# The last expert matrix of a turn by column halves, and the transposes behind the loop with it

## The chip, the cores and the metric

The kernel runs on one core of one Trainium2 chip. The metric is device time of one execution in microseconds (us). Engines: TensorE (PE, its weight loads as PEld), VectorE (DVE), ScalarE (ACT), GpSimd (POOL) and SyncE (SP), whose queue issues the weight loads.

## The reference

Two transformer blocks on 256 tokens of width 1024, all float32, one after the other:

```python
u = rms_norm(h, norm1_gain);  proj = u @ w_in                     # block 1
h = h + concat(gla(...), gqa(...)) @ w_out
h = h + hier_moe(rms_norm(h, norm2_gain), ...)                    # 64 experts, 2 for each token
x = rms_norm(h, final_gain)
h = rms_norm_2(x, g_pre_mix);  proj = h @ w_in_2                  # block 2: 1024 x 3072
...                                                               # block attention, retention,
...                                                               # cross attention, feed-forward

def run_block(xb, e):                                             # one expert
    return (silu(xb @ w_gate[e]) * (xb @ w_up[e])) @ w_down[e]    # 1024 -> 512 -> 1024
```

A token's two expert outputs are weighted by its gates and summed. All 64 experts are needed, and each has three matrices of 2 MB.

## The kernel before, in words

The expert loop has 16 turns of four experts (q = 0 to 3). The twelve matrices of a turn come in the order gate, up, down for each q and go through a ring of six slots (`slot`, RING = 6); SP issues a load when the unit six earlier is done (`moe_slot_free`). With the inputs given one round of 16 turns does. In a turn:

- `gather` picks the tokens of the next four experts, up to 32 for each, by a product of x with a selection matrix, in two halves of 512 columns (banks 2 and 3); ACT and DVE scale them into `xg` (L1628, L2156).
- `hidden` (L1100) makes gate and up products with four column tiles of 32 side by side; each of its 32 matmuls is 128 columns wide.
- ACT takes silu of the gate (L1648), DVE multiplies it by up (L2179) and transposes the result into `hT` (L2184).
- `down` (L1129) multiplies hT by the down matrix: 16 matmuls 256 columns wide, bank 6 or 7. ACT (L1654) and DVE (L2190) copy two pieces each, 32 x 256, into `y_batch`.
- Four products with `sel_gateT` (L1164) put the 128 rows of y_batch back on the tokens, weighted by the gates: token tile t = 0 with both column halves, then t = 1, in banks 0 to 3. DVE adds each to x (L2199), counted in the semaphore `moe_xadd`.
- `memory_rows` (L1115) does a share of the second block's products for cross attention.

For q = 3, PE's order is: gate, first half gather, up, second half gather, down, the four combining products. A float32 matmul counts as two instructions in the profile, a transpose as one.

The last down matrix of the last turn is loaded in two halves (`last_load`, L478 and L479). A partition holds four rows of the matrix, 16 KB in a row, so a half is two whole rows of it; `down` waits for the second half in its middle.

Behind the loop PE transposes x (`transposes("pm", ...)`, L678: eight for each token tile), ACT and DVE evict them with a gain (L1500, L1839) into xT, and the first projection, w_in_2 in six units of 512 columns (L1201), takes them: unit 0 with t = 0 and all eight k, then t = 1. The unit's weights arrive in two halves of four k each. The sums of squares (L1488) and the scales follow beside the projection, whose evictions (L1679, L2227) use them. Each engine's queue is written out by hand and runs in order.

Of the kernel before, what the change touches and what calls it, by code (L numbers as in the profile page):

```python
# [9 lines left out]
ALU = mybir.AluOpType  # L10
ACT = mybir.ActivationFunctionType
# [125 lines left out]
def build(nc, t_in, consts, out):  # L137

    c1_at, c2_at = consts["c1_at"], consts["c2_at"]
    with ExitStack() as ctx:  # L140
# [5 lines left out]

        sems, counted = {}, {}
        for signal, stages in (
                ("ss", "n1 mm att n2 fin pm om+pc oc+pf of"),
                ("rstd", "n1 mm gqa att n2 fin pm ret om+pc oc+pf of"),  # L150
# [4 lines left out]
            base = 0  # L155
            for group in stages.split():
                names = group.split("+")
                for i, stage in enumerate(names):
                    counted[f"{stage}_{signal}"] = ("all_" + signal, base + i + 1 - len(names), len(names))
                base += (1 if group == "gqa" else TT) * len(names)  # L160

# [281 lines left out]
        def post_wait(eng, u):  # L443

            eng.wait_ge(*at(f"w2_in{u % POST_RING}", 32 * (u // POST_RING + 1)))

# [4 lines left out]
        def _(sp):  # L451
# [95 lines left out]
            for u, (src, view, signal, value) in enumerate(post):  # L547
# [6 lines left out]
                if isinstance(src, tuple):  # L554
                    for w in range(2):
                        sp.dma_start(dst[:, :, w, :], src[w]).then_inc(S(f"w2_in{u % POST_RING}"), 16)
                else:
                    h = src.shape[1] // 2
                    sp.dma_start(dst[:, 0:h, :], src[:, 0:h, :]).then_inc(S(f"w2_in{u % POST_RING}"), 16)
                    sp.dma_start(dst[:, h:, :], src[:, h:, :]).then_inc(S(f"w2_in{u % POST_RING}"), 16)  # L560
# [110 lines left out]
        def _(pe):  # L671
# [413 lines left out]
            with pe.Fori(0, rounds) as c, pe.Fori(0, NB) as b:  # L1085
# [32 lines left out]
                def down(q):  # L1118
# [3 lines left out]
                    if q >= 2:  # L1122
                        pe.wait_ge(*at("moe_y_a", it * (2 * BATCH) + 2 * q - 2))
                        pe.wait_ge(*at("moe_y_v", it * (2 * BATCH) + 2 * q - 2))
                    for k in range(4):
                        if (q, k) == (BATCH - 1, 2):
                            pe.wait_ge(*at("moe_half", it * 16 + 16))
# [4 lines left out]
                    i.then_inc(S("moe_d"), 1)  # L1132

                pe.wait_ge(*at("moe_xg_a", it + 1))
                for q in range(BATCH):
# [23 lines left out]
                for n in range(4):  # L1159
                    t, half = n // 2, n % 2  # L1160
                    if n < 2:
                        pe.wait_ge(*at("moe_y_a", it * (2 * BATCH) + 2 * BATCH - 1 + half))
                        pe.wait_ge(*at("moe_y_v", it * (2 * BATCH) + 2 * BATCH - 1 + half))
                    pe.matmul(bank[n][:, :], sel_gateT[:, t * P:(t + 1) * P],  # L1164
                              y_batch[:, half * 512:(half + 1) * 512], start=True, stop=True
                              ).then_inc(S("moe_cmb"), 1)

# [17 lines left out]

            for t in range(TT):
                pe.wait_ge(S("moe_xadd"), rounds * (4 * NB) + 2 + 2 * t)
                transposes("pm", x, t, 4 + 2 * t)

            def in2_products():  # L1190

                for u in range(6):
                    post_wait(pe, u)
                    w = unit_of(u)
                    for t in range(TT):
                        if u == 0:
                            wait_T("pm", t)
                        else:
                            pe.wait_ge(*at(f"in2_ev{t}", u))
                        for k in range(KD):  # L1200
                            i = pe.matmul(bank[t][:, :], xT[:, k, t * P:(t + 1) * P], w[:, k, :], start=(k == 0),  # L1201
# [269 lines left out]
        def _(act):  # L1471
# [162 lines left out]
            with act.Fori(0, rounds) as c, act.Fori(0, NB) as b:  # L1634
# [3 lines left out]
                for q in range(BATCH):  # L1638
# [13 lines left out]
                    act.wait_ge(*at("moe_d", it * BATCH + q + 1))  # L1652
                    for m in (0, 2):
                        A(y_batch[TOK * q:TOK * (q + 1), SEQ * m:SEQ * (m + 1)],  # L1654
                          bank[6 + q % 2][TOK * m:TOK * (m + 1), 0:SEQ], ACT.Copy).then_inc(S("moe_y_a"), 1)
                    if q == BATCH - 1:
# [152 lines left out]
        def _(dve):  # L1809
# [351 lines left out]
            with dve.Fori(0, rounds) as c:  # L2161
                with dve.Fori(0, NB) as b:
# [12 lines left out]
                    for q in range(BATCH):  # L2175
# [10 lines left out]
                        if q == BATCH - 1:  # L2186
                            gathered(it + 1)
                        dve.wait_ge(*at("moe_d", it * BATCH + q + 1))
                        for m in (1, 3):
                            V.tensor_copy(y_batch[TOK * q:TOK * (q + 1), SEQ * m:SEQ * (m + 1)],  # L2190
                                          bank[6 + q % 2][TOK * m:TOK * (m + 1), 0:SEQ]).then_inc(S("moe_y_v"), 1)
                        if q == 2:
                            for n, kept in enumerate((kept_v, kept_k)):
                                V.copy_predicated(kept, first_round.bitcast(I32), bank[4][:, n * P:(n + 1) * P])
                    for n in range(4):
# [23 lines left out]

            evac_T("pm", 1)  # L2220
            scaled("fin", x, 6, row_gain[:, 1, :], x, "x_final")
# [350 lines left out]
```

## Time and profile before

| | us |
|---|---|
| median of 3 runs | 1500.99 (1500.38 to 1502.48) |
| span of the profiled execution | 1499.2 |
| time of the profiled execution beside its span | not given on the page |
| PE busy | 1257.3 (84%) |
| DVE busy | 434.2 (29%) |
| ACT busy | 281.8 (19%) |
| bytes moved | 492.98 MB, mean 329 GB/s |

The page divides the span into 40 slices of 37.5 us and gives each engine's busy share as a digit. The expert loop fills the slices with a DMA rate near 429 GB/s. The chain of waits follows the work back from the last instruction to what released it. The timeline lists instructions in order of time: start, duration, engine, line, operation, output and inputs, number of instructions, and in brackets how long the engine was idle before and what released it.

### The profile page before, as it was taken

The page shows a single profiled execution, that of the slowest core. Times are in us where ns is not written, and L with a number is a line of the kernel's source. Part 1 is how long each engine was busy: PE and PEld are TensorE (multiplying, and loading weights), DVE is VectorE, ACT ScalarE, POOL GpSimd, SP SyncE. Part 2 cuts the span into 40 slices and gives each one's busy share as a digit, 9 for nine tenths or more (in the row PEclk, how much of TensorE's full clock was granted, in tenths as well). Part 3 has the DMA queues.
Part 4 walks back from the last instruction along what each step waited for, and adds up shares of the span by engine and source line. Part 5 has one row for each costly group of instructions (what it writes and reads, how often), then busy time and mean ns, then how long its engine had stood idle before and what let it go on. Part 6 is the DMA issues. An engine that isn't in the chain of part 4 may idle for free.

```text
span 1499.2 us, 32856 instructions
## 1 busy us (share of the span) xinstructions
PE 1257.3 (84%) x14578; PEld 920.0 (61%) x14578; DVE 434.2 (29%) x921; ACT 281.8 (19%) x685; POOL 49.1 (3%) x89
## 2 busy tenths in 40 slices
PE   9999968677778777676776777677899999999998
PEld 5555846555556556565565565565655486888854
DVE  1663222122121121221221111212216213466644
ACT  3432211011111111110120111111212212111100
POOL 4101000000000000000000000000100000000000
PEclk9999998899988998998999899988999999999999
DMA  9439999999999999999999999999963352455420
GB/s 345 184 130 355 382 429 429 428 428 430 429 427 428 430 428 427 429 429 428 428 428 429 429 428 428 430 428 428 406 245 113 112 168 72 149 189 168 169 84 28
DMA packets 78525, 492.98 MB, mean 329 GB/s; under 512 B 4844, under 2 KB 28616, under 8 KB 53784
## 3 DMA queue, kind: packets, MB, share of 16 engines
q1 hardware_dynamic: 76560, 486.69, 79.3%
q0 software_dynamic: 1520, 4.91, 1.0%
q10 hardware_dynamic: 408, 0.86, 0.1%
q8 instruction: 27, 0.44, 0.1%
q14 instruction: 10, 0.08, 0.0%
HBM read 491.39 MB, written 1.05 MB: 328 GB/s over the span
## 4 chain that ended last, share of the span: by engine, by line
DMA 53%; PE 44%; DVE 1%; issue 1%; SPq 0%; ACT 0%; POOL 0%; DVEq 0%; POOLq 0%
DMA ring<-in_w_gate_dram 49%; PE bank L1406 7%; PE bank L1100 6%; PE bank L1201 6%; PE bank L784 4%; PE bank L1441 4%; PE bank L698 4%; PE bank L1371 2%; PE bank L722 2%; PE bank L942 2%; DMA ring<-in_w_up_dram 2%; DMA ring<-in_w_down_dram 2%; PE bank L1115 1%; PE bank L1129 1%; PE bank L678 1%
## 5 line engine op out<-in xcount | busy, mean ns | idle before, releaser
L1100 PE MATMUL bank<-ring,big 128*32 128x128 f32 x8192 | 301.7, 309 | 175.9 <-DMA ring<-in_w_gate_dram 113.5
L1100 PEld LDWEIGHTS bank<-ring,big 128*32 128x32 f32 x8192 | 260.3, 124 | 227.2 <-DMA ring<-in_w_gate_dram 86.1
L1129 PE MATMUL bank<-ring,big 128*32 128x256 f32 x2048 | 132.2, 399 | 44.3 <-DMA ring<-in_w_down_dram 43.5
L2179 DVE TENSOR_TENSOR big<-big,bank 128x128 f32<-128x128 f32 x64 | 24.2, 378 | 472.8 <-PE bank L1100 472.8
L1654 ACT ACTIVATE big<-bank 32x256 f32<-32x256 f32 x128 | 47.9, 374 | 446.9 <-PE bank L1129 445.4
L2190 DVE COPY big<-bank 32x256 f32<-32x256 f32 x128 | 54.1, 423 | 227.5 <-PE bank L1129 225.5
L1129 PEld LDWEIGHTS bank<-ring,big 128*32 128x32 f32 x2048 | 67.1, 113 | 85.0 <-issue 33.9
L1201 PE MATMUL bank<-ring,xT 128*128 128x512 f32 x192 | 86.5, 597 | 0.3 <-ACT xT L1500 0.3
L1115 PEld LDWEIGHTS bank<-aux,c 128*128 128x128 f32 x512 | 68.6, 209 | 15.7 <-issue 15.7
L1115 PE MATMUL bank<-aux,c 128*128 x512 | 77.5, 299 | 0.0
L1077 PE MATMUL bank<-big,xn 128*128 128x128 f32 x544 | 72.3, 288 | 0.2 <-DVE big L2127 0.2
L1077 PEld LDWEIGHTS bank<-big,xn 128*128 128x128 f32 x544 | 66.0, 199 | 7.5 <-issue 7.5
L784 PE MATMUL bank<-ring,xT 128*128 128x512 f32 (+1 forms) x160 | 67.5, 562 | 1.1 <-DMA ring<-in_w_in_dram 1.1
L1164 PE MATMUL bank<-big 128*128 128x512 f32 x128 | 58.7, 602 | 10.0 <-DVE big L2190 10.0
L1201 PEld LDWEIGHTS bank<-ring,xT 128*128 128x128 f32 x192 | 34.9, 190 | 38.3 <-issue 38.0
L1648 ACT ACTIVATE big<-bank 128x128 f32<-128x128 f32 x64 | 17.8, 278 | 193.3 <-PE bank L1100 193.1
L591 POOL TENSOR_SCALAR stat<-stat 128x1 f32<-128x1 f32 (+2 forms) x26 | 6.8, 260 | 1424.4 <-ACT mix L1488 960.8
L2199 DVE TENSOR_TENSOR x<-x,bank 128x512 f32<-128x512 f32 x64 | 44.1, 688 | 21.3 <-PE bank L1164 21.3
L1164 PEld LDWEIGHTS bank<-big 128*128 128x128 f32 x128 | 23.0, 189 | 40.2 <-ACT big L1654 21.1
L784 PEld LDWEIGHTS bank<-ring,xT 128*128 128x128 f32 x160 | 28.8, 190 | 25.6 <-issue 22.6
L698 PE MATMUL bank<-ring,xT 128*128 128x512 f32 x96 | 42.2, 592 | 0.0
L1406 PE MATMUL bank<-ring,row_gain 128*128 128x256 f32 x144 | 34.0, 379 | 0.0
(395 smaller groups left out, 1445.6 us busy)
## 6 DMA issues: line engine op xcount, KB each, us to landing
ring<-in_w_gate_dram SPq DMA_DIRECT2D x64, 2048.0 KB, 25.8
ring<-in_w_up_dram SPq DMA_DIRECT2D x64, 2048.0 KB, 27.2
ring<-in_w_down_dram SPq DMA_DIRECT2D x63, 2048.0 KB, 27.1
ring<-in_w_gate_up_dram SPq DMA_DIRECT2D x22, 1024.0 KB, 6.6
ring<-in_w_in_dram SPq DMA_DIRECT2D x14, 1024.0 KB, 16.6
ring<-in_w_down_dram SPq DMA_DIRECT2D x12, 1024.0 KB, 7.0
ring<-in_w_in_dram SPq DMA_DIRECT2D x3, 2048.0 KB, 25.3
ring<-in_w_out_dram SPq DMA_DIRECT2D x2, 2048.0 KB, 18.4
```

The source lines that it names most:

```text
L698: i = pe.matmul(bank[product_bank(name, u, t)][:, 0:n], a, w[:, k, :], start=(k == 0), stop=(k == KD - 1))
L784: i = pe.matmul(bank[t][:, 0:n], xT[:, k, t * P:(t + 1) * P], w[:, k, :], start=(k == 0), stop=(k == KD - 1))
L1077: i = pe.matmul(bank[2 + half][:, (k % 4) * P:(k % 4 + 1) * P], xn[:, t, k * P:(k + 1) * P], sel[:, t, :], start=(t == 0), stop=(t == TT - 1))
L1100: i = pe.matmul(dst[TOK * j:TOK * (j + 1), 0:P], xg[:, k, TOK * q:TOK * (q + 1)], w[:, k, j * P:(j + 1) * P], start=(k == 0), stop=(k == K ...
L1115: i = pe.matmul(bank[4][:, c:c + n], memT[:, k, t * P:(t + 1) * P], weights[k][:, bass.ds(b * n, n)], start=(k == 0), stop=(k == KD - 1))
L1129: i = pe.matmul(bank[6 + q % 2][TOK * m:TOK * (m + 1), 0:SEQ], hT[:, q % 2, TOK * k:TOK * (k + 1)], w[:, k, SEQ * m:SEQ * (m + 1)], start= ...
L1164: pe.matmul(bank[n][:, :], sel_gateT[:, t * P:(t + 1) * P], y_batch[:, half * 512:(half + 1) * 512], start=True, stop=True).then_inc(S("mo ...
L1201: i = pe.matmul(bank[t][:, :], xT[:, k, t * P:(t + 1) * P], w[:, k, :], start=(k == 0), stop=(k == KD - 1))
L1406: j = pe.matmul(gate_up_bank(i, m), left[:, k, :], right[:, k, :, :], start=(first and k == 0), stop=(k == 3), skip_group_check=not first)
L1441: i = pe.matmul(b[:, c], left[:, k, :], right[:, k, c], start=(n == 0 and k == 0), stop=(n == len(DOWN_UNITS) - 1 and k == h - 1))
L1654: A(y_batch[TOK * q:TOK * (q + 1), SEQ * m:SEQ * (m + 1)], bank[6 + q % 2][TOK * m:TOK * (m + 1), 0:SEQ], ACT.Copy).then_inc(S("moe_y_a"), 1)
L2190: V.tensor_copy(y_batch[TOK * q:TOK * (q + 1), SEQ * m:SEQ * (m + 1)], bank[6 + q % 2][TOK * m:TOK * (m + 1), 0:SEQ]).then_inc(S("moe_y_v" ...
```

## The change

The last down matrix of a turn is treated by column halves, in every turn. Its load, in the last turn, brings columns 0 to 511 of all four rows first, then columns 512 to 1023. `last_down(half)` makes 16 matmuls of 128 columns in bank 6 or 7; its evictions are 32 x 128, two for each engine and half. PE's order for q = 3 is now: gate, both half gathers, up, `last_down(0)`, `combine(0)` (column half 0 for both token tiles), `last_down(1)`, `combine(1)`. DVE's order: first half's copies, two additions, second half's copies, two additions.

Behind the loop the transposes come by column halves, half 0 for both token tiles, then half 1. DVE evicts three of the four blocks, ACT the last one, behind both its squares. Unit 0 of the projection runs k = 0 to 3 for t = 0 and t = 1 and then k = 4 to 7, and waits for its second weight half only then (a semaphore `w2_first` of its own for the first).

```diff
             def last_load(expert):
-                dst, h = slot(PRE_UNITS + 2 * RING - 1), SLOT // 2
-                sp.dma_start(dst[:, 0:h], w[:, 0:h]).then_inc(S(f"moe_in{RING - 1}"), 16)
-                sp.dma_start(dst[:, h:], w[:, h:]).then_inc(S("moe_half"), 16)
+                dst = slot(PRE_UNITS + 2 * RING - 1).rearrange("p (k c) -> p k c", k=4)
+                w = w.rearrange("p (k c) -> p k c", k=4)
+                sp.dma_start(dst[:, :, 0:D // 2], w[:, :, 0:D // 2]).then_inc(S(f"moe_in{RING - 1}"), 16)
+                sp.dma_start(dst[:, :, D // 2:], w[:, :, D // 2:]).then_inc(S("moe_half"), 16)
...
+                def last_down(half):
+                    q = BATCH - 1
+                    if half == 0:
+                        arrive("down", q)
+                        pe.wait_ge(*at("moe_hT", it * BATCH + q + 1))
...
+                    else:
+                        pe.wait_ge(*at("moe_half", it * 16 + 16))
...
+                    for k in range(4):
+                        for m in range(4):
+                            c = half * (D // 2) + P * m
+                            i = pe.matmul(bank[6 + half][TOK * m:TOK * (m + 1), SEQ:SEQ + P],
+                                          hT[:, q % 2, TOK * k:TOK * (k + 1)], w[:, k, c:c + P],
+                                          start=(k == 0), stop=(k == 3), tile_position=(0, TOK * m))
+                    i.then_inc(S("moe_d" if half else "moe_dh"), 1)
+
+                def combine(half, tiles):
+                    for t in tiles:
+                        if t == 0:
+                            pe.wait_ge(*at("moe_y_a", it * (2 * BATCH + 2) + 2 * BATCH + 2 * half))
+                            pe.wait_ge(*at("moe_y_v", it * (2 * BATCH + 2) + 2 * BATCH + 2 * half))
+                        pe.matmul(bank[2 * half + t][:, :], sel_gateT[:, t * P:(t + 1) * P],
+                                  y_batch[:, half * 512:(half + 1) * 512], start=True, stop=True
+                                  ).then_inc(S("moe_cmb"), 1)
...
                     if q == 3:
                         pe.wait_ge(*at("moe_xadd", it * 4 + 4))
                         gather(it + 1, 0)
+                        gather(it + 1, 1)
                     hidden("up", q, bank[5], "moe_gu")
...
-                    if q == 3:
-                        gather(it + 1, 1)
-                    down(q)
-                for n in range(4):
-                    t, half = n // 2, n % 2
...
+                    if q < BATCH - 1:
+                        down(q)
+                last_down(0)
+                combine(0, (0, 1))
+                last_down(1)
+                combine(1, (0, 1))
...
-            for t in range(TT):
-                pe.wait_ge(S("moe_xadd"), rounds * (4 * NB) + 2 + 2 * t)
-                transposes("pm", x, t, 4 + 2 * t)
+            def pm_transposes(half):
+                for t in range(TT):
+                    pe.wait_ge(S("moe_xadd"), rounds * (4 * NB) + 1 + 2 * half + t)
+                    for k in range(4 * half, 4 * half + 4):
+                        i = pe.transpose(bank[4 + 2 * t + half][:, (k % 4) * P:(k % 4 + 1) * P], x[:, t, k * P:(k + 1) * P], ident)
+                    i.then_inc(S("pm_tp"), 1)
+            pm_transposes(0)
+            pm_transposes(1)
...
-                    for t in range(TT):
...
+                    for lo, t in (((0, 0), (0, 1), (4, 0), (4, 1)) if u == 0 else ((0, 0), (0, 1))):
...
             for t in range(TT):
-                act.wait_ge(S("moe_xadd"), rounds * (4 * NB) + 2 + 2 * t)
+                act.wait_ge(S("moe_xadd"), rounds * (4 * NB) + 3 + t)
                 square("fin", x, 6, mix, t)
-                evac_T("pm", 1, tiles=(t,))
+            act.wait_ge(*at("pm_tp", 4))
+            for k in range(4):
+                i = A(xT[:, 4 + k, P:2 * P], bank[7][:, k * P:(k + 1) * P], ACT.Copy, scale=col_gain[:, 1, 4 + k:5 + k])
...
+                    last_rows(0)
                     for n in range(4):
-                        t, half = n // 2, n % 2
+                        half, t = n // 2, n % 2
                         xs = x[:, t, half * 512:(half + 1) * 512]
+                        if n == 2:
+                            last_rows(1)
                         dve.wait_ge(*at("moe_cmb", it * 4 + n + 1))
                         V.tensor_tensor(xs, xs, bank[n][:, :], ALU.add).then_inc(S("moe_xadd"), 1)
...
-            evac_T("pm", 1)
+            for n, (half, t) in enumerate(((0, 0), (0, 1), (1, 0))):
```

## Rows read from the trace of the kernel before

**Rows 1.** The page's 40 slices: PE busy in tenths, GB/s moved by DMA.

```profile
PE   9999968677778777676776777677899999999998
...
GB/s 345 184 130 355 382 429 429 428 428 430 429 427 428 430 428 427 429 429 428 428 428 429 429 428 428 430 428 428 406 245 113 112 168 72 149 189 168 169 84 28
```

**Rows 2.** The chain of waits, last turn to projection: start us, us, what.

```profile
1043.55 26.58 DMA ring<-in_w_down_dram
...
1071.30 0.43 DVE big L2190
...
1077.69 13.97 PE bank L1201 x32
```

**Rows 3.** The waits: engine, line, waited for: us in total, times, longest.

```profile
PE bank L1100 <- DMA ring<-in_w_gate_dram: 113.5, 45, 3.1
```

**Rows 4.** The page's instruction groups and DMA issues.

```profile
L1648 ACT ACTIVATE big<-bank 128x128 f32<-128x128 f32 x64 | 17.8, 278 | 193.3 <-PE bank L1100 193.1
...
ring<-in_w_up_dram SPq DMA_DIRECT2D x64, 2048.0 KB, 27.2
```

**Rows 5.** The timeline of PE and its weight loads, end of the last turn.

```profile
1062.12 2.05 PE L1077 MATMUL bank<-big,xn 128*128 128x128 f32 x16
...
1065.13 1.96 PE L1100 MATMUL bank<-ring,big 128*32 128x128 f32 x64 [0.96 <-DMA ring<-in_w_up_dram]
...
1067.01 2.05 PE L1077 MATMUL bank<-big,xn 128*128 128x128 f32 x16
...
1068.99 2.24 PE L1129 MATMUL bank<-ring,big 128*32 128x256 f32 x32
...
1070.16 0.59 PEld L1129 LDWEIGHTS bank<-ring,big 128*32 128x32 f32 x16 [0.58 <-DMA ring<-in_w_down_dram]
...
1071.87 3.67 PE L1164 MATMUL bank<-big 128*128 128x512 f32 x8 [0.63 <-DVE big L2190]
...
1075.38 2.04 PE L678 MATMUL bank<-c,x 128*128 128x128 f32 x16
```

**Rows 6.** The timeline of DVE and ACT, same stretch.

```profile
1067.15 0.38 DVE L2179 TENSOR_TENSOR big<-big,bank 128x128 f32<-128x128 f32 x1 [7.37 <-PE bank L1100]
...
1067.56 0.31 DVE L2184 STREAM_TRANSPOSE big<-big 128x128 f32<-128x128 f32 x1
...
1071.30 0.88 DVE L2190 COPY big<-bank 32x256 f32<-32x256 f32 x2 [1.51 <-PE bank L1129]
...
1073.00 0.69 DVE L2199 TENSOR_TENSOR x<-x,bank 128x512 f32<-128x512 f32 x1 [0.82 <-PE bank L1164]
...
1074.58 1.06 ACT L1488 ACTIVATE mix<-x 128x1024 f32<-128x1024 f32 x1 [1.97 <-DVE x L2199]
...
1075.58 0.69 DVE L2199 TENSOR_TENSOR x<-x,bank 128x512 f32<-128x512 f32 x1 [0.17 <-PE bank L1164]
...
1076.45 1.14 ACT L1500 ACTIVATE xT<-bank,col_gain 128x128 f32<-128x128 f32 x4 [0.72 <-PE bank L678]
...
1076.83 1.31 DVE L1839 TENSOR_TENSOR xT<-bank,col_gain 128x512 f32<-128x512 f32 x2
```

**Rows 7.** Stretches: us, busy us (instructions) of each engine, granted clock, DMA share, GB/s.

```profile
1043.60:1050.00 6.40, 4.45 (x74) 4.07 (x74) 0.43 (x2) 1.15 (x4) 0.00 (x0) 0.75 0.99 421
1050.00:1060.00 10.00, 8.30 (x120) 6.78 (x120) 2.04 (x6) 0.75 (x2) 0.00 (x0) 0.82 1.01 429
...
1078.00:1080.00 2.00, 2.00 (x6) 0.84 (x5) 1.34 (x2) 2.00 (x7) 1.20 (x3) 1.00 1.06 388
```

**Rows 8.** The same view, short stretches of the last turn.

```profile
1024.00:1026.00 2.00, 1.08 (x14) 0.94 (x14) 0.00 (x0) 0.00 (x0) 0.00 (x0) 1.00 0.96 410
1026.00:1028.00 2.00, 2.00 (x24) 1.08 (x28) 0.00 (x0) 0.00 (x0) 0.00 (x0) 0.57 1.00 426
```

**Rows 9.** One load: its issue in SP's timeline, its size and time to landing.

```profile
1054.58 0.39 SPq L559 DMA_DIRECT2D ring<-in_w_in_dram  x1
...
ring<-in_w_in_dram SPq DMA_DIRECT2D x1, 1024.0 KB, 17.6
```

More of the change, by code:

```diff
@@ L147, in build @@
         sems, counted = {}, {}
+        PM_COUNTS = {"tp": 4, "Tv": 3, "Ta": 1}
         for signal, stages in (
@@ L159, in build @@
                     counted[f"{stage}_{signal}"] = ("all_" + signal, base + i + 1 - len(names), len(names))
-                base += (1 if group == "gqa" else TT) * len(names)
+                base += PM_COUNTS[signal] if group == "pm" and signal in PM_COUNTS else (1 if group == "gqa" else TT) * len(names)
         for signal, counts in (("mm", (10, 4, 12, 4, 4, 4)), ("ev0", (5, 2, 6, 2, 2, 2)),
@@ L1132, in down @@
                     i.then_inc(S("moe_d"), 1)
+                def last_down(half):
[3 more added lines that the diff above has]
+                        pe.wait_ge(*at("moe_hT", it * BATCH + q + 1))
+                        pe.wait_ge(*at("moe_y_a", it * (2 * BATCH + 2) + 2 * q - 2))
+                        pe.wait_ge(*at("moe_y_v", it * (2 * BATCH + 2) + 2 * q - 2))
+                    else:
+                        pe.wait_ge(*at("moe_half", it * 16 + 16))
+                    w = slot(PRE_UNITS + MOE_UNITS.index(("down", q))).rearrange("p (k c) -> p k c", k=4)
+                    for k in range(4):
[13 more added lines that the diff above has]
+                                  ).then_inc(S("moe_cmb"), 1)
                 pe.wait_ge(*at("moe_xg_a", it + 1))
@@ L1154, in _ @@
                         memory_rows(3)
-                    if q == 3:
-                        gather(it + 1, 1)
-                    down(q)
-                for n in range(4):
-                    t, half = n // 2, n % 2
[L1161 to L1166, printed above, removed]
+                    if q < BATCH - 1:
[4 more added lines that the diff above has]
+                combine(1, (0, 1))
             def unit_of(g):
@@ L1651, in _ @@
                         gathered(it + 1)
[L1652 to L1656, printed above, removed]
+                    if q < BATCH - 1:
+                        act.wait_ge(*at("moe_d", it * BATCH + q + 1))
+                        for m in (0, 2):
+                            A(y_batch[TOK * q:TOK * (q + 1), SEQ * m:SEQ * (m + 1)],
+                              bank[6 + q % 2][TOK * m:TOK * (m + 1), 0:SEQ], ACT.Copy).then_inc(S("moe_y_a"), 1)
+                    else:
+                        for half in range(2):
+                            act.wait_ge(*(at("moe_d", it * BATCH + BATCH) if half else at("moe_dh", it + 1)))
+                            for m in (0, 2):
+                                c = half * (D // 2) + P * m
+                                A(y_batch[TOK * q:TOK * (q + 1), c:c + P],
+                                  bank[6 + half][TOK * m:TOK * (m + 1), SEQ:SEQ + P], ACT.Copy).then_inc(S("moe_y_a"), 1)
                         for home, kept in homes:
@@ L2187, in _ @@
                             gathered(it + 1)
+                        if q == BATCH - 1:
+                            break
                         dve.wait_ge(*at("moe_d", it * BATCH + q + 1))
@@ L2194, in _, with last_rows @@
                                 V.copy_predicated(kept, first_round.bitcast(I32), bank[4][:, n * P:(n + 1) * P])
+                    def last_rows(half):
+                        dve.wait_ge(*(at("moe_d", it * BATCH + BATCH) if half else at("moe_dh", it + 1)))
+                        for m in (1, 3):
+                            c = half * (D // 2) + P * m
+                            V.tensor_copy(y_batch[TOK * (BATCH - 1):TOK * BATCH, c:c + P],
+                                          bank[6 + half][TOK * m:TOK * (m + 1), SEQ:SEQ + P]).then_inc(S("moe_y_v"), 1)
+                    last_rows(0)
                     for n in range(4):
-                        t, half = n // 2, n % 2
+                        half, t = n // 2, n % 2
                         xs = x[:, t, half * 512:(half + 1) * 512]
+                        if n == 2:
+                            last_rows(1)
                         dve.wait_ge(*at("moe_cmb", it * 4 + n + 1))
@@ L2218, in two_chunks @@
                 return dst[:, 2 * j:2 * j + 2, :].rearrange("p k s -> p (k s)")
-            evac_T("pm", 1)
+            for n, (half, t) in enumerate(((0, 0), (0, 1), (1, 0))):
+                k = slice(4 * half, 4 * half + 4)
+                dve.wait_ge(*at("pm_tp", n + 1))
+                V.tensor_tensor(xT[:, k, t * P:(t + 1) * P], bank[4 + 2 * t + half][:, :].rearrange("p (k s) -> p k s", k=4),
+                                col_gain[:, 1, k].unsqueeze(2).to_broadcast([P, 4, P]), ALU.mult).then_inc(S("pm_Tv"), 1)
+            dve.wait_ge(*at("pm_tp", 4))
             scaled("fin", x, 6, row_gain[:, 1, :], x, "x_final")
```

28 lines of the change are left out of this document (17 added, 11 removed).

## The prediction, before the run

> **What bounds the kernel now.** I read the page's 40 slices first. From the sixth slice to the twenty-eighth DMA moves about 429 GB/s; behind that the rate falls, and TensorE (PE) is busy in nine tenths or more of most slices [rows 1]. So expert loop and second block have different limits. The chain of waits says where one hands over to the other: the last half of the last expert matrix, issued at 1043.55, lands 26.58 us later, at 1070.13; from 1077.69 on the chain is PE alone, beginning with 32 instructions of the first projection [rows 2]. What the change can touch on the path is the 7.56 us between these two, and the work just ahead of them.
>
> That the loop is bound by DMA I read in two more places. PE waited 113.5 us in it for gate matrices alone [rows 3], and a matrix lands 27.2 us after its issue [rows 4], against 2.10 MB / 429 GB/s = 4.9 us for its transfer: some five matrices are always queued ahead.
>
> The timeline of PE then shows the last turn's end: half a gather, a wait of 0.96 us for the up matrix, up product, the other half gather, down product with a pause of 0.58 us for its second half, four combining products, sixteen transposes, projection [rows 5]. The timelines of VectorE (DVE) and ScalarE (ACT) show what lies between them: the product and transposition that make hT, the evictions, the four additions to x, the evictions of the transposes [rows 6].
>
> **The change, part by part.** In all turns but the last the work sits beside the load stream: the PE adds no product (as many matmul columns as before) but one more round of eviction, under 3 us a turn, against 27.2 us from issue to landing. I take 0 there. In the last turn PE's queue is strictly in order, so I add it up from the first half gather on.
>
> *Gather moved ahead of the up product.* Half a gather takes 1067.01 to 1068.99 = 1.98 us from start to start [rows 5]. Two of them from 1062.12 end at 1066.08; the up matrix has landed by 1065.13. So 0.96 us of waiting is filled, and the up product starts 0.95 later, at 1066.08. DVE's product started 2.02 us behind the start of the up product (1065.13 to 1067.15), hT was ready 0.72 later (1067.15 to 1067.87) [rows 6]. So hT comes at 1068.82, and with 0.14 for the hand-over (DVE's first copy ends at 1071.73, PE goes on at 1071.87 [rows 2, 5]) the down product starts at 1068.96, against 1068.99 before. Nothing won or lost, but the gather that covered hT's 0.93 us is gone from under it.
>
> *First column half.* 16 matmuls of 128 columns are 32 instructions; the 64 of the up product, also 128 columns wide, needed 2.02 us to their reader, so 1.02 with the half of it (upper end 1.14, the 16 wide instructions of the second half, 1070.16 to 1071.30). Evictions start at 1069.98. Each engine now copies two pieces 32x128 and both must be done: DVE's two of 32x256 took 0.88. Ends for one narrow piece: 0.22, half of that, and 0.38, DVE's 128-wide product; ACT's 128-wide copy has 0.278 [rows 4], nearest in shape, and I take 0.30. 1069.98 + 0.60 + 0.14 = 1070.72: the first combining pair starts.
>
> *First combining pair, in front of the second half.* The four combining products took 1071.87 to 1075.38 = 3.51, so a pair takes 1.76 and ends at 1072.48. Here the plan of the change meets PE's order. The second half of the matrix is there before: 1070.13, later by what its smaller pieces cost. Before shows no such load of an expert matrix; the projection's units come in 2 KB pieces like it, at 388 GB/s, against 421 to 429 in the loop [rows 7], which makes the matrix 5.4 us instead of 4.9. Ends: 0 and 0.5 later, so 1070.7 at the latest, 1.8 us before PE is free. The load by columns is thus hidden, and so is the gain that the earlier half was to bring. On SP's queue the two issues stand where they stood; what is queued behind them, the projection's units, comes 0.5 later at most, and whether PE notices is settled with the projection below.
>
> *Second half, second pair.* Product 1072.48 to evictions at 1073.50; DVE is free by then (its two additions for the first pair start at 1071.85 and 1072.71 and end at 1073.40). Evictions and hand-over 0.74: second pair at 1074.24. From a combining product's start to the first addition are 1.13 (1071.87 to 1073.00), the next comes 0.86 later (1073.00 to 1075.58 in three steps) and takes 0.69: x complete at 1076.92, against 1076.27.
>
> *Transposes and projection.* Before, 1076.27 to 1077.69 went on DVE's loop end and ACT's and DVE's evictions of all transposes; DVE began its own 0.56 behind the last addition. Now the transposes of the first column half run on PE behind the second pair (1074.24 + 1.76 = 1076.00, eight of sixteen, so 1.0 us: under the additions). DVE starts at 1076.92 + 0.56 = 1077.48, evicts one block in 0.65 (half of 1.31), and PE's projection starts 0.10 later, at 1078.23. The later blocks follow each 0.65, while each quarter of the unit takes PE 13.97/4 = 3.5 us; ACT, which squares two tiles first (1.06 each and the reading of a sum) and evicts one block (1.14), is done before 1080 and not needed before 1088.7. The first half of the projection's weights, issued at 1054.58, landed 17.6 us later, at 1072.2 [rows 9]; 0.5 later still is early. The unit's sum over t = 0 ends 3.5 us later than before, 0.7 of ACT's eviction follows it, and 3.5 us of products and then transposes cover that.
>
> **Sum.** 1078.23 - 1077.69 = **+0.5 us**. In other words: from the start of the second half's products to x complete it is 4.44 instead of 6.09 (1070.18 to 1076.27), and the tail behind is 0.11 shorter, but the second half starts 2.30 later, because the first half's eviction and combining pair stand ahead of it in PE's queue. Ends: two narrow products up to 0.12 more each; two eviction rounds 0.16 less or more each; hand-overs +-0.1 together: +0.1 to +1.1. The phase behind is PE alone, so it passes this on. The page gives no time of the profiled execution besides its span, 1499.2; the median of the runs, 1500.99, is 1.8 above it, which I take as what lies around it. 1500.99 + 0.5 = **1501.5**.
>
> A rule that speaks against the change: where the old order went from gather to down product, from the whole array to 32-column tiles, the down product starts at 1068.99, inside the gather's modelled 2.05 us [rows 5], so I see no gap. The Trainium skill, TensorEngine Tiling (Array Packing), "Key Properties", says that changing the tiling mode drains TensorE. The new order puts one such switch more on the path, between the first pair and the second half; by the row it costs nothing, by the rule one drain, which no row prices and which the upper end of the sum holds.
>
> **Rivals.** 0.2%, 3.0 us, is about what a measurement of this kernel tells from no change.
>
> *A, the landing is the limit as the plan has it.* If the first pair were done by 1070.66, the second half would start at its landing: 1070.68 + 1.02 + 0.74 + 2.68 + 0.56 + 0.65 + 0.10 = 1076.43, 1.3 us earlier: 1499.7. For it: all terms are small and some are mine. Against: the first pair must end 1.8 us sooner than summed, and gathers and up product ahead of it are fixed: the gathers follow the last gate product, the up product follows them. It also bounds the gain: no way of this tail gives 3 us.
>
> *B, a low clock in the tail.* New gaps on PE of 0.93, 0.74 and 0.74 us stand between 1068 and 1074. The granted clock was 0.57 in 1026 to 1028, behind 2 us in which PE was busy 1.08, and a second row, 1028 to 1030, is like it [rows 8]; at 0.50, 1.2 GHz, that is 4 x 0.43 / 0.50 = 3.4 us. One such fall over busy work costs half, 1.7: +2.2, 1503.2. For it: that fall came behind gaps of about 1 us. Against: the old tail had gaps of 0.96, 0.58 and 0.63 and kept 1.00, and the new one is fuller ahead of 1068. By TensorE: Matmul & The Clock Gate of the Trainium skill ("Why this matters for your kernels"), only idle gaps longer than any here lose the clock, which would strike this rival; the fall near 1026 disagrees, and I keep it.
>
> *C, slower: the same fall, held on into the projection.* Means of 0.75 over 6.4 us and 0.82 over the 10 behind them [rows 7] are 3.2 + 3.6 = 6.8 us at 1.2 GHz. Starting at 1074 or later that costs 3.4, with the sum +3.9: 1504.9. It decides from a second low stretch following the first; then the change is slower by 0.26%. Against: projection and combining products are the densest work of the kernel, and the row behind the old tail, 1078 to 1080, has 1.00.
>
> *D, the loop starves.* If the last down matrix's slot came free so late that the queue ran dry, each turn would pay. It decides from a delay of 27.2 - 4.9 = 22 us; the change adds under 3. Passing it by 1 us in 15 turns would give 1516.
>
> **How the numbers follow.** Forecast 0.70, A 0.12, B 0.11, C 0.05, D 0.01, rest 0.01. The runs of before scatter from 1500.38 to 1502.48, about 1 us either way, which belongs to every case. Range 1499.3 (A less scatter) to 1503.8 (B and some). Faster by over 0.2% would need a gain beyond A: 0.03. Slower: C, D and a large scatter on B: 0.06. Within: 0.91.
>
> **What would show it.** In the timeline of after: both half gathers back to back and the up product about 1 us later; the second half's products behind the first pair, not behind a DMA; four gaps in PE of 0.6 to 0.95 us around evictions; projection starting 0.1 to 1.1 us later, counted from the landing of the up matrix. If the second half starts on a DMA, A or a slow load is right; a clock under 1.00 between 1066 and 1085 is B or C; a DMA rate under 420 in the loop is D. The prediction is wrong if the projection starts earlier than before.

## The result, and the profile after

The changed kernel takes 1503.57 us (median of 13 runs) against 1500.70 before (13 runs): ratio 1.0016, 95% interval 1.0008 to 1.0023, so 2.4 us slower with 1.2 to 3.5 as its ends. The point lies inside the bound of 0.2% (3.0 us) that the prediction set for no change, the upper end of the interval a little beyond it. The median is in the predicted range, but nearer to its rival B (1503.2) than to the forecast (1501.5).

The profiled execution has a span of 1501.8, 2.6 more than the 1499.2 of before. First, where the difference lies: the projection starts at 1080.32 instead of 1077.69 [rows 2], 2.63 later, and from there to the end of the span it is 421.48, against 421.51 before. So all of it is ahead of the projection. The chain of waits of the changed kernel (start, us, what):

```profile
1032.92 27.23 DMA ring<-in_w_gate_dram
...
1060.19 2.73 PE bank L1102 x64
1062.92 4.60 PE bank L1079 x32
...
1080.32 13.97 PE bank L1240 x32
```

Before, this chain came over the landing of the last down matrix at 1070.13 [rows 2]. Now it leaves the load stream ten microseconds sooner, at the landing of the last gate matrix, and is PE's from there on. PE's timeline:

```profile
1060.19 2.73 PE L1102 MATMUL bank<-ring,big 128*32 128x128 f32 x64 [2.67 <-DMA ring<-in_w_gate_dram]
1062.85 4.67 PE L1079 MATMUL bank<-big,xn 128*128 128x128 f32 x32
1067.45 1.96 PE L1102 MATMUL bank<-ring,big 128*32 128x128 f32 x64
1070.54 1.08 PE L1148 MATMUL bank<-ring,big 128*32 128x128 f32 x32 [1.13 <-DVE big L2233]
1072.43 1.95 PE L1159 MATMUL bank<-big 128*128 128x512 f32 x4 [0.82 <-DVE big L2251]
1074.32 1.08 PE L1148 MATMUL bank<-ring,big 128*32 128x128 f32 x32
1076.23 1.95 PE L1159 MATMUL bank<-big 128*128 128x512 f32 x4 [0.83 <-DVE big L2251]
1078.02 1.91 PE L1216 MATMUL bank<-c,x 128*128 128x128 f32 x16
1080.32 13.97 PE L1240 MATMUL bank<-ring,xT 128*128 128x512 f32 x32 [0.39 <-DVE xT L2285]
```

Three things are to be seen here. The wait for the up matrix, 0.96 us in [rows 5], is gone. Gate product and gathers are slow: 2.73 us for the gate, where the up product of the same shape has 1.96, and 4.60 for two half gathers (1062.85 to 1067.45), where one took 1.98 before. And the second half's product, at 1074.32, waits for no DMA: it stands behind the first pair. Its data had landed long before, as two rows show (the issue in SP's timeline; the load's size and us from issue to landing):

```profile
1044.95 0.62 SPq L481 DMA_DIRECT2D ring<-in_w_down_dram  x1
```

```profile
ring<-in_w_down_dram SPq DMA_DIRECT2D x1, 1024.0 KB, 25.5
```

1044.95 + 25.5 = 1070.45, 0.3 later than the second half in [rows 2] and 3.9 before its use. The columns behind the busy times are granted clock, DMA share and GB/s:

```profile
1060.00:1064.00 4.00, 3.81 (x69) 3.42 (x70) 0.00 (x0) 0.28 (x1) 0.00 (x0) 0.65 0.97 397
1064.00:1067.40 3.40, 3.40 (x29) 3.33 (x27) 0.00 (x0) 0.00 (x0) 0.00 (x0) 0.91 1.04 382
1067.40:1070.50 3.10, 2.00 (x66) 1.69 (x64) 1.00 (x3) 0.94 (x4) 0.00 (x0) 1.00 1.05 387
```

Between 1060 and 1067 PE's clock was partly at 1.2 GHz (0.65 and 0.91 on the mean), then at 2.4 again (1.00). DVE's timeline answers to [rows 6]:

```profile
1071.67 0.61 DVE L2251 COPY big<-bank 32x128 f32<-32x128 f32 x2 [0.91 <-PE bank L1148]
...
1078.22 0.69 DVE L2261 TENSOR_TENSOR x<-x,bank 128x512 f32<-128x512 f32 x1 [0.17 <-PE bank L1159]
```

Two narrow pieces take 0.61, where two wide ones took 0.88; x is complete at 1078.22 + 0.69 = 1078.91.

### The profile page after: what moved, and what is told of

Same layout as the page of the kernel before. It is cut to its first block, busy times and chain, and to the rows that moved or that the text cites. A ratio compares the mean times of both kernels' runs of the same rounds, so it can differ in the third digit from the quotient of the medians.

```text
span 1501.8 us, 33944 instructions
## 1 busy us (share of the span) xinstructions
PE 1258.4 (84%) x15090; PEld 921.6 (61%) x15090; DVE 436.9 (29%) x954; ACT 286.2 (19%) x713; POOL 48.6 (3%) x89
## 4 chain that ended last, share of the span: by engine, by line
DMA 54%; PE 44%; DVE 1%; issue 1%; SPq 0%; ACT 0%; DVEq 0%; POOL 0%; POOLq 0%
DMA ring<-in_w_gate_dram 53%; PE bank L1445 7%; PE bank L1102 6%; PE bank L1240 6%; PE bank L786 4%; PE bank L1480 4%; PE bank L700 4%; PE bank L724 2%; PE bank L1410 2%; PE bank L944 2%; PE bank L1079 1%; DMA ring<-in_w_in_dram 1%; PE bank L1117 1%; PE bank L680 1%; PE bank L760 0%
## 5 line engine op out<-in xcount | busy, mean ns | idle before, releaser
L1102 PE MATMUL bank<-ring,big 128*32 128x128 f32 x8192 | 296.1, 305 | 158.4 <-DMA ring<-in_w_gate_dram 110.4
L1102 PEld LDWEIGHTS bank<-ring,big 128*32 128x32 f32 x8192 | 254.6, 122 | 208.6 <-DMA ring<-in_w_gate_dram 86.2
L1129 PE MATMUL bank<-ring,big 128*32 128x256 f32 x1536 | 100.8, 404 | 20.1 <-DMA ring<-in_w_down_dram 19.7
L1694 ACT ACTIVATE big<-bank 32x256 f32<-32x256 f32 x96 | 36.0, 375 | 366.6 <-PE bank L1129 365.5
L2241 DVE COPY big<-bank 32x256 f32<-32x256 f32 x96 | 40.5, 422 | 183.1 <-PE bank L1129 181.6
L1159 PE MATMUL bank<-big 128*128 128x512 f32 x128 | 68.9, 665 | 26.4 <-DVE big L2251 26.4
L1240 PE MATMUL bank<-ring,xT 128*128 128x512 f32 x192 | 86.5, 597 | 0.4 <-DVE xT L2285 0.4
L1129 PEld LDWEIGHTS bank<-ring,big 128*32 128x32 f32 x1536 | 49.8, 114 | 51.3 <-issue 21.0
L1079 PE MATMUL bank<-big,xn 128*128 128x128 f32 x544 | 69.1, 288 | 0.2 <-DVE big L2176 0.2
L1148 PE MATMUL bank<-ring,big 128*32 128x128 f32 x1024 | 34.7, 276 | 26.5 <-DMA ring<-in_w_down_dram 16.3
L1148 PEld LDWEIGHTS bank<-ring,big 128*32 128x32 f32 x1024 | 26.6, 110 | 45.2 <-issue 45.2
```

Of the source, the lines that this page charges most:

```text
L1079: i = pe.matmul(bank[2 + half][:, (k % 4) * P:(k % 4 + 1) * P], xn[:, t, k * P:(k + 1) * P], sel[:, t, :], start=(t == 0), stop=(t == TT - 1))
L1102: i = pe.matmul(dst[TOK * j:TOK * (j + 1), 0:P], xg[:, k, TOK * q:TOK * (q + 1)], w[:, k, j * P:(j + 1) * P], start=(k == 0), stop=(k == K ...
L1148: i = pe.matmul(bank[6 + half][TOK * m:TOK * (m + 1), SEQ:SEQ + P], hT[:, q % 2, TOK * k:TOK * (k + 1)], w[:, k, c:c + P], start=(k == 0), ...
L1159: pe.matmul(bank[2 * half + t][:, :], sel_gateT[:, t * P:(t + 1) * P], y_batch[:, half * 512:(half + 1) * 512], start=True, stop=True).the ...
```

## The experiments

Theory 1: moving the gather took away the wait that used to take up a low clock, so that PE is on the path from the last gate matrix on, and the order product, pair, product, pair costs some 1 us besides. Theory 2: that order alone costs 2.6. Theory 3: the load in 2 KB pieces, or something behind the loop, does. The measure that tells them apart is the time from the start of the last gate product to the start of the projection, since both ends are in every profile: 20.13 after, and 17.46 before, from this row of its PE timeline to the projection in [rows 2]:

```profile
1060.23 1.95 PE L1100 MATMUL bank<-ring,big 128*32 128x128 f32 x64 [1.93 <-DMA ring<-in_w_gate_dram]
```

| kernel | median, us | ratio to before (95%) | gate product to projection, us | clock fell in between |
|---|---|---|---|---|
| before | 1500.70 | | 17.46 | no |
| changed | 1503.57 | 1.0016 (1.0008 to 1.0023) | 20.13 | yes |
| changed, again | 1503.45 | 1.0014 (1.0005 to 1.0024) | 20.12 | yes |
| gather back | 1502.76 | 1.0010 (1.0001 to 1.0019) | 19.13 | yes |
| products first | 1500.56 | 0.9997 (0.9988 to 1.0006) | 17.23 | no |
| both | 1500.54 | 0.9999 (0.9990 to 1.0008) | 17.16 | no |
| idle products | 1501.92 | 1.0006 (0.9997 to 1.0015) | 18.28 | no |
| part behind the loop alone | 1501.56 | 1.0005 (0.9996 to 1.0014) | 17.66 | yes |
| early gather alone | 1501.99 | 1.0009 (1.0000 to 1.0018) | 17.40 | no |
| both, ACT first | 1500.51 | 0.9996 (0.9987 to 1.0005) | 16.80 | yes |

The ratios are to the kernel before on the same chip. Its median was 1501.01 beside gather back, products first, both, and idle products, and 1500.98 beside the others. From the projection to the end of the span it is 421.4 to 421.5 in every one of these profiles, so theory 3's second half falls for all of them at once. The measure leaves out what lies ahead of it, and that varies: the last gate product starts between 1059.86 and 1060.30 in the kernel before and in all profiles of the changed one, but at 1062.55 and 1062.36 with idle products and with the part behind the loop alone, whose profiled executions were the slowest of their eleven (1504.08 and 1503.26). Why the gate matrix came later there is not known. The fences below are PE's timeline.

**Second half gather behind the up product again.**

```diff
                     if q == 3:
                         gather(it + 1, 0)
-                        gather(it + 1, 1)
                     hidden("up", q, bank[5], "moe_gu")
+                    if q == 3:
+                        gather(it + 1, 1)
```

> The changed kernel with one edit: the second half gather goes back behind the up product, as before the change. Theory 1 (PE has been on the path since the landing of the last gate matrix, so that a low clock in the two gathers reaches the end; with one gather behind the up product the wait for the up matrix takes it up again): the first half's product starts within 0.4 us of 1069.0 in the timeline, the projection 1.0 to 1.5 us later than in the kernel before, the median 1.0 to 1.5 us above the kernel before, and the scatter of runs as small as before. Theory 2 (the order product, pair, product, pair alone costs the 2.6 us): still 2.3 or more. Theory 3 (the load in 2 KB pieces or something behind the loop costs it): still 2.3 or more, with the path through a DMA or behind the projection's start.

```profile
1060.77 2.86 PE L1102 MATMUL bank<-ring,big 128*32 128x128 f32 x64 [2.41 <-DMA ring<-in_w_gate_dram]
1063.56 2.75 PE L1079 MATMUL bank<-big,xn 128*128 128x128 f32 x16
1066.24 1.96 PE L1102 MATMUL bank<-ring,big 128*32 128x128 f32 x64
...
1070.11 1.08 PE L1148 MATMUL bank<-ring,big 128*32 128x128 f32 x32
...
1079.90 13.97 PE L1241 MATMUL bank<-ring,xT 128*128 128x512 f32 x32 [0.39 <-DVE xT L2286]
```

Half a hit. The clock fell here too, over the gate product (2.86) and the first gather (2.68 to the next start). That is 1.6 us more than at 2.4 GHz, of which the wait for the up matrix could take 0.96 at most; the up product has no wait left, and the first half's product starts at 1070.11, not near 1069.0; of that, 0.54 is a later start of the gate product, and counted from there it is 9.34 us against 8.76 before, 0.58 later. The order's price is untouched (9.79 from that product to the projection, 9.78 in the changed kernel). The median, 1.75 above before, is higher than I expected and lower than theory 2 has it, though the intervals of this kernel and of the changed one overlap.

**Both products ahead of both pairs.**

```diff
                 last_down(0)
-                combine(0, (0, 1))
                 last_down(1)
+                combine(0, (0, 1))
                 combine(1, (0, 1))
...
                     last_rows(0)
+                    last_rows(1)
                     for n in range(4):
...
-                        if n == 2:
-                            last_rows(1)
```

> The changed kernel with one edit: both halves' products in front of both combining pairs (DVE copies both halves before its four additions); the gathers stay together ahead of the up product. Theory 1 and the sum of the steps: the second half starts behind the first or at its landing near 1070.5, one eviction round leaves the path; the projection starts 0.3 us earlier than in the kernel before where the clock holds over the gathers and 0.8 later where it falls there, so -0.3 to +0.8 against before. Theory 2: -0.3 whatever the clock does. Theory 3: still +2.3 or more.

```profile
1060.14 1.95 PE L1102 MATMUL bank<-ring,big 128*32 128x128 f32 x64 [2.67 <-DMA ring<-in_w_gate_dram]
...
1068.88 1.08 PE L1148 MATMUL bank<-ring,big 128*32 128x128 f32 x32 [1.14 <-DVE big L2233]
1070.52 1.08 PE L1148 MATMUL bank<-ring,big 128*32 128x128 f32 x32 [0.56 <-DMA ring<-in_w_down_dram]
...
1077.37 13.97 PE L1240 MATMUL bank<-ring,xT 128*128 128x512 f32 x32 [0.39 <-DVE xT L2284]
```

With the clock at 1.00 the projection starts 0.23 sooner after the gate product than before, as summed for that case, and the second half now does wait for its landing, 0.56 us. The median is within the interval of no change, 3.0 below the changed kernel's. The clock held in this profile, so its number must be set beside a profile of the changed kernel with a held clock; that is done below.

**Both edits.**

> The changed kernel with both edits: second half gather behind the up product, and both products in front of both pairs. What stays of the change is the load by column halves, narrow products and evictions, and transposes and projection by halves. Theory 1: the second half's product waits for its landing near 1070.5 and the projection starts 0.1 to 0.4 us earlier than in the kernel before; median 0 to 0.6 us below it. Theory 2: the same as the kernel with the products first, within 0.2 us. Theory 3: still +2.3 or more.

```profile
1060.57 1.96 PE L1102 MATMUL bank<-ring,big 128*32 128x128 f32 x64 [2.67 <-DMA ring<-in_w_gate_dram]
...
1065.47 1.95 PE L1102 MATMUL bank<-ring,big 128*32 128x128 f32 x64 [0.96 <-DMA ring<-in_w_up_dram]
...
1070.89 1.08 PE L1148 MATMUL bank<-ring,big 128*32 128x128 f32 x32 [0.47 <-DMA ring<-in_w_down_dram]
...
1075.44 1.91 PE L1217 MATMUL bank<-c,x 128*128 128x128 f32 x16
1077.73 13.97 PE L1241 MATMUL bank<-ring,xT 128*128 128x512 f32 x32 [0.39 <-DVE xT L2285]
```

Up product and second half each wait for their matrix again, and the chain has its slack back. 17.16: 0.3 sooner than before. The median, 0.47 below before, is no measurable gain.

**Idle products in the wait for the last gate matrix.**

```diff
+                    if q == 3:
+                        pe.wait_ge(*at("moe_y_a", it * (2 * BATCH + 2) + 4))
+                        pe.wait_ge(*at("moe_y_v", it * (2 * BATCH + 2) + 4))
+                        for _ in range(7):
+                            pe.matmul(bank[7][:, 384:512], xn[:, 0, 0:P], xn[:, 0, 0:P], start=True, stop=True)
                     hidden("gate", q, bank[q % 2], "moe_g")
```

> The changed kernel with seven idle products 128x128 on PE (1.7 us at full clock) in the wait ahead of the last expert's gate product of every turn, their output unused. Theory 1 (the clock falls behind that wait of 2.7 us and stretches the gate product and the gathers): the granted clock stays at 1.00 from 1060 to 1068, the gate product takes 1.95 instead of 2.73 us, two gathers 4.0 instead of 4.7, and the projection starts 1.0 to 1.4 us later than in the kernel before instead of 2.6; median 0.7 to 1.6 above before. Theory 2 and theory 3: the clock is not the cause, the median stays 2.3 or more above before.

```profile
1059.81 1.83 PE L1171 MATMUL bank<-xn 128*128 128x128 f32 x14
1062.55 1.95 PE L1102 MATMUL bank<-ring,big 128*32 128x128 f32 x64 [0.91 <-DMA ring<-in_w_gate_dram]
1064.43 3.84 PE L1079 MATMUL bank<-big,xn 128*128 128x128 f32 x32
1068.20 1.96 PE L1102 MATMUL bank<-ring,big 128*32 128x128 f32 x64
...
1080.83 13.97 PE L1245 MATMUL bank<-ring,xT 128*128 128x512 f32 x32 [0.39 <-DVE xT L2290]
```

Work was added to PE and the median came nearer to before: 0.9 above it. The gate product is at 1.95, the gathers at 3.77 from start to start, and 18.28 against 20.13 us is left to the projection. Theory 2 would have had this at 20.1. But the clock held in profiles without idle products too (the table), so this one profile doesn't show that they were what held it.

**The changed kernel again, timed, and three more profiles of it.**

> The changed kernel itself, once more, for a second look at its clock and for the comparison on one chip. Theory 1: projection 20.1 us behind the start of the last gate product where the clock falls between the two (as in its first profile), 18.3 where it does not, as in the kernel with idle products; median 1.5 to 2.9 us above before. Theories 2 and 3: 20.1 whatever the clock does.

> The changed kernel unaltered, one more profile, to find an execution in which the clock holds at 1.00 from the last gate product on. Theory 1: from the start of that product to the projection 18.3 us where it holds and about 20.1 where it falls. If it is 20.1 with the clock at 1.00, the idle products of the earlier experiment did something else.

> The same as the look before it: 18.3 us where the clock holds over gate product and gathers, about 20.1 where it falls.

> The same as the two looks before it: 18.3 us where the clock holds over gate product and gathers, about 20.1 where it falls.

Timed again, its ratio is 1.0014. In that profile and in the first two of the three more the clock fell over gate product and gathers, and the time to the projection is 20.12 in each; these are two rows of the first:

```profile
1060.03 2.74 PE L1102 MATMUL bank<-ring,big 128*32 128x128 f32 x64 [2.69 <-DMA ring<-in_w_gate_dram]
...
1080.15 2.38 PE L1240 MATMUL bank<-ring,xT 128*128 128x512 f32 x5 [0.39 <-DVE xT L2285]
```

In the third it held, with a granted clock of 1.00 from the gate product to the projection:

```profile
1060.13 1.96 PE L1102 MATMUL bank<-ring,big 128*32 128x128 f32 x64 [2.68 <-DMA ring<-in_w_gate_dram]
1062.02 3.84 PE L1079 MATMUL bank<-big,xn 128*128 128x128 f32 x32
1065.78 1.95 PE L1102 MATMUL bank<-ring,big 128*32 128x128 f32 x64
1068.87 1.08 PE L1148 MATMUL bank<-ring,big 128*32 128x128 f32 x32 [1.14 <-DVE big L2233]
1070.77 1.95 PE L1159 MATMUL bank<-big 128*128 128x512 f32 x4 [0.82 <-DVE big L2251]
1072.66 1.08 PE L1148 MATMUL bank<-ring,big 128*32 128x128 f32 x32
...
1078.65 13.97 PE L1240 MATMUL bank<-ring,xT 128*128 128x512 f32 x32 [0.38 <-DVE xT L2285]
```

18.52. The kernel is the same to the letter, so the fall costs 1.60, and 18.52 - 17.46 = 1.06 is the price of the change at full clock. The wait ahead of the gate product was 2.66 to 2.69 us in all five profiles, so its length did not decide whether the clock fell. It fell in four of five; 1.06 + 0.8 x 1.60 = 2.3 is near the 2.4 that the runs show, but five profiles are few, and a share of a half would also fit the interval. The three single executions took 1503.40 and 1503.22 with the fall and 1501.90 without it; the kernel before, once beside them, took 1502.08, so single times decide nothing.

Two numbers from above can now be set beside 18.52. Idle products had 18.28: the 0.24 lies between the up product and the first half's product (2.84 us instead of 3.09), where that profile names the down matrix's landing as what PE waited for last; why it is shorter is open. Products first had 17.23, so the order costs 1.29 at a held clock. A fall would cost that kernel 1.60 less the 0.56 of its wait for the second half, so that the stretches put it 1.3 to 1.9 below the changed kernel. By the ratios it is some 2.9 below. The two intervals leave room for 1.9, but the runs alone don't divide the loss between order and fall; only the profiles do.

**One part of the change alone, in the kernel before.** The part behind the loop (combining and additions by halves, transposes, evictions, projection unit):

> The kernel before with one part of the change alone: combining products and additions by column half, transposes, their evictions and the first projection unit by halves; loop products, gathers and the last load as before. Theory 1: x is complete as early as before, and the first block's eviction on DVE ends 0.1 us before ACT's did; projection within 0.2 us of before, median within 0.3 us. Theory 3 (something behind the loop costs): 2 us or more above before.

```profile
1062.36 3.50 PE L1101 MATMUL bank<-ring,big 128*32 128x128 f32 x64 [2.68 <-DMA ring<-in_w_gate_dram]
...
1067.78 1.95 PE L1101 MATMUL bank<-ring,big 128*32 128x128 f32 x64
...
1074.21 3.67 PE L1165 MATMUL bank<-big 128*128 128x512 f32 x8 [0.63 <-DVE big L2208]
...
1080.02 13.97 PE L1216 MATMUL bank<-ring,xT 128*128 128x512 f32 x32 [0.39 <-DVE xT L2241]
```

The clock fell here (gate product 3.50), and the old order swallowed most of it: 17.66, 0.20 more than before. The wait for the up matrix took up all but 0.52 (gate product to up product 5.42 instead of 4.90), and the pause of 0.58 in the down product [rows 5], which is gone here, took 0.3 of that: the combining products start 11.85 behind the gate product, 11.64 before. This is the nearest to a fall in the kernel before, which has one profile, with a wait of 1.93 and no fall. The median is 0.58 above before, more than I expected and far from theory 3, and its interval includes 1. And the early gather:

> The kernel before with one part of the change alone: the second half gather ahead of the up product in every turn. Theory 1: with the clock at 1.00 the down product starts where it did (about 8.8 us behind the last gate product), no change; in runs in which the clock falls behind the wait for that gate matrix, up product and down product come 1.5 us later and so does the projection; median 0.2 to 1.5 us above before and more scatter. Theory 2 (order of products and pairs alone): no change at all.

```profile
1061.00 1.95 PE L1100 MATMUL bank<-ring,big 128*32 128x128 f32 x64 [2.67 <-DMA ring<-in_w_gate_dram]
1062.88 3.84 PE L1077 MATMUL bank<-big,xn 128*128 128x128 f32 x32
...
1069.75 2.19 PE L1129 MATMUL bank<-ring,big 128*32 128x256 f32 x32 [1.14 <-DVE big L2183]
...
1078.40 13.97 PE L1200 MATMUL bank<-ring,xT 128*128 128x512 f32 x32 [0.28 <-ACT xT L1499]
```

With the clock held there is no loss in the path (17.40). The median is 1.01 above, and no change lies at the lower edge of its interval. I infer that the loss comes from executions with a fall, which would lose up to 1.6; it is not shown, for this kernel has one profile, and that one without a fall.

**Both edits, and ACT evicts the first block.**

```diff
+            act.wait_ge(*at("pm_tp", 1))
+            for k in range(4):
+                i = A(xT[:, k, 0:P], bank[4][:, k * P:(k + 1) * P], ACT.Copy, scale=col_gain[:, 1, k:k + 1])
+            i.then_inc(S("pm_Ta"), 1)
             for t in range(TT):
                 act.wait_ge(S("moe_xadd"), rounds * (4 * NB) + 3 + t)
...
-            for n, (half, t) in enumerate(((0, 0), (0, 1), (1, 0))):
+            for n, (half, t) in ((1, (0, 1)), (2, (1, 0))):
```

> The kernel with both edits (second half gather behind the up product, both products ahead of both pairs) and one more: ACT evicts the first block of transposes, ahead of its squares, and DVE the second and third, so that the projection need not wait for DVE's loop end. From the timeline of the kernel with both edits: transposes start at 1075.44, four take 0.44, ACT begins some 0.6 behind their start and takes 1.14, hand-over 0.1: projection at 1077.3 instead of 1077.73. Theory 1: median 0.3 to 0.5 us below the kernel with both edits, 0.6 to 1.0 below before. If the scale chain behind ACT's later squares or the second block's weights become the limit: no gain.

```profile
1060.05 2.90 PE L1102 MATMUL bank<-ring,big 128*32 128x128 f32 x64 [2.43 <-DMA ring<-in_w_gate_dram]
...
1074.93 1.91 PE L1217 MATMUL bank<-c,x 128*128 128x128 f32 x16
1076.85 13.97 PE L1241 MATMUL bank<-ring,xT 128*128 128x512 f32 x32
```

From transposes to projection 1.92 instead of 2.29 with both edits (1075.44 to 1077.73), the 0.4 expected, and 16.80 in all, in spite of a fall over the gate product: the shortest of all. The up product waits for nothing here, nor does the second half's product: the two waits of the kernel with both edits (0.96 and 0.47) took up the fall, and the combining products start 11.34 behind the gate product here and 11.33 there. The median did not follow: equal to that of both edits and 0.47 below before, inside the interval. It beats the changed kernel; that it beats the one before is shown for the stretch alone.

## Why the prediction was right, and where it was not

*What bounds, and the loop:* right. No turn but the last pays, and the phase behind the projection's start passes the difference on unchanged.

*Gather moved, "nothing won or lost":* the step that failed. At full clock its result holds: with the held clock the first half's product starts 8.74 us behind the gate product, 8.76 before. That is partly luck, since two errors cancel: the two gathers take 3.76 back to back (1062.02 to 1065.78), not twice 1.98, and the hand-over from DVE's transposition to PE is 0.35 (1068.52, by DVE's timeline, to 1068.87), not 0.14. But the wait of 0.96 that the gather filled was the slack between gate and up matrix. Without it, a clock that falls behind the last gate matrix's wait reaches the end: 1.60 us, in four of five profiles. I had put the low clock (rival B) into the new gaps between 1068 and 1074, where every profile of the changed kernel has 1.00, and given it 0.11; its price, 1.7, was close. My sign for B, a clock under 1.00 between 1066 and 1085, missed the fall, which was over by 1065. That the median came out inside the range is owed to the room left for B there, at another place than the fall's.

*Product, evictions, pairs:* the mechanism is right, each term a little small. With the held clock and in the first profile alike, product to pair is 1.9 instead of 1.76, twice, since evictions start 1.13 behind the product's start (1070.54 to 1071.67), the upper end, not 1.02; a pair up to the second half's product 1.89 instead of 1.76; second pair to projection 4.09 instead of 3.99. Together 1.06 where the sum had 0.54, near the end of its +0.1 to +1.1. (The ends as I listed them add up to 1.2 at the top.) In the first profile, with the fall, the projection is 2.63 later, outside that.

*Tiling mode:* a pair followed by transposes takes 1.79 (1076.23 to 1078.02), followed by tiled products 1.89 (1072.43 to 1074.32). The Trainium skill, TensorEngine Tiling (Array Packing), "Key Properties", says that changing the tiling mode drains TensorE. The trace agrees with 0.10, if that difference is the drain, which no run isolates; then I was wrong to read none from [rows 5].

*Load by columns, hidden:* right. In the first profile it lands 0.3 later than before, and nobody waits for its second half. *Rival A:* it needs the pairs behind both products; then the landing is the limit and the gain is 0.2 to 0.3, not 1.3, because both pairs follow. *C and D:* not seen in any profile.

Open stays what decides whether the clock falls behind a wait of 2.67 us. By the Trainium skill, TensorE: Matmul & The Clock Gate, "Why this matters for your kernels", it is longer idle gaps than that which lose the clock; these runs show it both ways at this length. Over all kernels, without idle products, it fell in five of nine profiles with a wait of 2.66 to 2.69, and in both with 2.41 and 2.43. What went before differed: in the four profiles of the changed kernel with the fall the clock was low in 1040 to 1044 (0.57 to 0.62), in the one without it in 1044 to 1048 (0.61). But with the second gather back, and with the part behind the loop alone, it was low as late as 1052 to 1054 (0.50) and 1048 to 1052 (0.57), and fell all the same, so no rule comes out of this.

## What to carry to other kernels

An engine's wait for a load is slack for what runs ahead of it: before work is moved into it, ask which disturbance it absorbs now, and price the new path at the low clock too. In an in-order queue, splitting a product into halves gains only if nothing that needs the first half's eviction stands ahead of the second half; put both products first and let the eviction run under the second. Here that was worth 1.3 us against the changed kernel and 0.2 to 0.3 against the one before, on the stretch at a held clock.

## What the runs showed of the hardware

The same program on the same data took 18.52 or 20.12 us for one stretch, by whether PE's clock fell behind a wait of equal length. Seven idle products in that wait, 1.83 us of PE, came with a held clock in the one profile taken and a median 1.5 us lower than the changed kernel's. The intervals of the two medians overlap; the projection's start behind the gate product is the firmer number: 18.28 against 20.12 with the fall and 18.52 without it.
